# An encoder layer on eight cores: the mixer's and FFN's matmuls in four column tiles during attention, and the convolution's inputs copied out of PSUM by VectorE

### What does this kernel compute?

```python
# x (16, 2048, 1024) float32; width 1024, FFN width 2816
u = rms_norm(h, norm_mix)
q, k, v, xl, gl = split(u @ w_in)                 # 512 | 128 | 128 | 512 | 512
q = rope(rms_norm(q)); k = rope(rms_norm(k))      # 8 query heads, 2 kv heads of 64
attn_out = softmax(q k^T / 8) v                   # no mask, all 2048 keys
xc = depthwise_conv4(xl)                          # taps at -1, 0, +1, +2
y = rg_lru(xc, forward) + rg_lru(xc, backward)    # sigmoid gates and a linear scan, both ways
lru_out = y * gelu(gl)
h = h + concat(rms_norm(attn_out), rms_norm(lru_out)) @ w_out
u = rms_norm(h, norm_ffn)
h = h + (silu(u @ w_gate) * (u @ w_up)) @ w_down
```

### What does the change do?

While attention runs (up to the last `pv`, the flag `narrow`), each 128-column matmul of `out`, `gu` and `dn` becomes four matmuls of 32 columns into the four column tiles that `pv` uses too. The same products are summed in the same banks. The input projections `pj` stay as they were. The copy of positions 6 to 9 becomes an item `xe` of VectorE, costed at 0.7 us where the copy on ScalarE was 0.6, so the planner works out a new order for all engines; the semaphore `staged` becomes two.

```diff
+    "xe": ("DVE", 0.7)                                  # in KINDS; RANK: 'xe': 1
...
+def evicted(pos):
+
+    return "xe" if 6 <= pos < 10 else "ev"
...
-            add("ev", g, pos)
+            add(evicted(pos), g, pos)
...
-                return [(q_sq, qk_no(g, pos) + 1), (q_nm, 2 * qk_no(g, pos) + 2)] if pos < 6 else [(staged, 8 * g + pos - 5)]
+                return [(q_sq, qk_no(g, pos) + 1), (q_nm, 2 * qk_no(g, pos) + 2)] if pos < 6 else [staged(g, pos)]
...
+            def dense(out, w, rhs, start, stop):
+                if not narrow:
+                    return mm(out, lhsT=w, rhs=rhs, start=start, stop=stop)
+                for f in range(4):
+                    ins = mm(out[32 * f:32 * f + 32, :], lhsT=w[:, 32 * f:32 * f + 32], rhs=rhs, start=start, stop=stop)
+                return ins
+
+            narrow = True
...
                     ins.then_inc(weighed, 2)
+                    narrow = i < NSEQ * NSTEP - 1
...
-                        ins = mm(out, lhsT=wr[w_slot[n]][:, k, :], rhs=mx[:, k, :], start=k == 0, stop=k == 7)
+                        ins = dense(out, wr[w_slot[n]][:, k, :], mx[:, k, :], k == 0, k == 7)
...
-                        ins = mm(out, lhsT=wr[w_slot[n]][:, k, :], rhs=u2T[:, k, :], start=k == 0, stop=k == 7)
+                        ins = dense(out, wr[w_slot[n]][:, k, :], u2T[:, k, :], k == 0, k == 7)
...
-                        ins = mm(out, lhsT=wdb[d_slot[n]][:, f, :], rhs=ffT[:, 11 * hf + f, :],
-                                 start=hf == 0 and f == 0, stop=hf == 1 and f == 10)
+                        ins = dense(out, wdb[d_slot[n]][:, f, :], ffT[:, 11 * hf + f, :], hf == 0 and f == 0, hf == 1 and f == 10)
...
-                        q.at(act(out=stg[m % 4], in_=src, func=AF.Copy if pos < 10 else AF.Gelu_apprx_tanh)).then_inc(staged, 1)
+                        q.at(act(out=stg[m % 4], in_=src, func=AF.Gelu_apprx_tanh)).then_inc(staged_g, 1)
...
+                elif kind == "xe":
+                    pos = item[2]
+                    m = 8 * g + pos - 6
+                    q.wait_ge(stg_out[m % 4], 16 * (m // 4))
+                    q.wait_ge(proj, 14 * g + PJ_ORDER.index(pos) + 1)
+                    q.at(engine.tensor_copy(out=stg[m % 4], in_=bank(bank_of[("pj",) + item[1:]]))).then_inc(staged_x, 1)
```

More of the change, by code:

```diff
@@ L109 @@
 }
-RANK = {'xss': 0, 'pj': 6.5, 'qy': 1.15, 'qz': 2, 'score': 1, 'pv': 2.5, 'gate': 2, 'mss': 0.58, 'hss': 3.5, 'out': 3.99, 'gu': 8, 'dn': 5.5, 'xsq': 4.95, 'xr': 3.0, 'ev': 1, 'qr': 0, 'exp': 2, 'tanh': 2, 'decay': 4, 'root': 5.59, 'mr': 2.65, 'hr': 0.43, 'hsq': 3.5, 'gt': 2.76, 'u': 3.83, 'qm': 0.58, 'rot': 1, 'o': 0.94, 'sums': 3.0, 'tap': 5.5, 'gx': 2.5, 'rx': 3, 'scan': 0.5, 'lro': 6.03, 'att': 2.5, 'msq': 2, 'mnm': 0.5, 'ra': 0.5, 'hadd': 1, 'u2': 2, 'gs': 0, 'ff': -0.09, 'hd': 1.89, 'st': 1.6, 'tap0': 1.5, 'cast': 1.26, 'square': 0, 'both': 2.87, 'wcast': 1.47, 'hs': 3.85, 'x': -0.03, 'rope': 1.44, 'q': -0.52, 'sl': 0.5, 'os': 2.2, 'rs': 1.74, 'cl': -0.19, 'zg': 0, 'lrs': 6.4, 'rec': 4.55, 'res': -1.97, 'attl': 2.0}
+RANK = {'xss': 0, 'pj': 6.5, 'qy': 1.15, 'qz': 2, 'score': 1, 'pv': 2.5, 'gate': 2, 'mss': 0.58, 'hss': 3.5, 'out': 3.99, 'gu': 8, 'dn': 5.5, 'xe': 1, 'xsq': 4.95, 'xr': 3.0, 'ev': 1, 'qr': 0, 'exp': 2, 'tanh': 2, 'decay': 4, 'root': 5.59, 'mr': 2.65, 'hr': 0.43, 'hsq': 3.5, 'gt': 2.76, 'u': 3.83, 'qm': 0.58, 'rot': 1, 'o': 0.94, 'sums': 3.0, 'tap': 5.5, 'gx': 2.5, 'rx': 3, 'scan': 0.5, 'lro': 6.03, 'att': 2.5, 'msq': 2, 'mnm': 0.5, 'ra': 0.5, 'hadd': 1, 'u2': 2, 'gs': 0, 'ff': -0.09, 'hd': 1.89, 'st': 1.6, 'tap0': 1.5, 'cast': 1.26, 'square': 0, 'both': 2.87, 'wcast': 1.47, 'hs': 3.85, 'x': -0.03, 'rope': 1.44, 'q': -0.52, 'sl': 0.5, 'os': 2.2, 'rs': 1.74, 'cl': -0.19, 'zg': 0, 'lrs': 6.4, 'rec': 4.55, 'res': -1.97, 'attl': 2.0}
 KB = {"x": 512, "rope": 512, "q": 128, "os": 256, "sl": 16, "rs": 16, "cl": 512, "zg": 512, "lrs": 256, "rec": 512, "res": 2048,
@@ L271, in after @@
         return [("rot", g, pos)]
-    if kind == "ev":
+    if kind in ("ev", "xe"):
         m = 8 * g + item[2] - 6
@@ L275, in after @@
     if kind == "st":
-        return [("ev",) + item[1:]]
+        return [(evicted(item[2]),) + item[1:]]
     if kind == "q":
@@ L599, in freed_by @@
     if kind == "pj":
-        return ("qm" if item[2] in QK else "ev",) + item[1:]
+        return ("qm" if item[2] in QK else evicted(item[2]),) + item[1:]
     if kind == "gate":
@@ L624, in frees @@
         return [item]
-    return [item] if kind == "ev" and item[2] not in QK else []
+    return [item] if kind == "xe" or kind == "ev" and item[2] not in QK else []
 def place(plan):
@@ L868, in build @@
         x_sq, x_ss, x_rs, x_u = signal("x_sq"), signal("x_ss"), signal("x_rs"), signal("x_u")
-        proj, v_out, staged = signal("proj"), signal("v_out"), signal("staged")
+        proj, v_out, staged_x, staged_g = signal("proj"), signal("v_out"), signal("staged_x"), signal("staged_g")
         q_sq, q_ss, q_rs, q_nm, q_pm, q_rt = (signal("q_" + n) for n in ("sq", "ss", "rs", "nm", "pm", "rt"))
@@ L883, in qk_no, with staged @@
             return 5 * g + (0 if pos == 0 else pos - 1)
+        def staged(g, pos):
+            return (staged_x, 4 * g + pos - 5) if pos < 10 else (staged_g, 4 * g + pos - 9)
         def gate_no(s, cc, n, q, b):
@@ L1430, in _ @@
                     dst = (xl_d[s][fc - 6] if fc < 10 else gl_d[s][fc - 10])[:, c * 512:c * 512 + 512]
-                    q.wait_ge(staged, m + 1)
+                    q.wait_ge(*staged(g, item[2]))
                     starts(q.at(engine.dma_start(out=dst, in_=stg[m % 4])), stg_out[m % 4])
```

### What does the profiler show before the change?

The page is one execution under the profiler, slowest core; times in us unless marked ns, Lnnn a source line. Parts: engine busy times, 40 slices in busy tenths (PEclk is TensorE's granted clock), DMA queues, the critical chain, the costliest instruction groups (busy, mean ns, idle before and its releaser), DMA issues.

```text
span 1894.8 us, 28059 instructions; the slowest of 8 cores (1874.8 to 1894.8 us)
## 1 busy us (share of the span) xinstructions
PE 1723.1 (91%) x10256; PEld 674.9 (36%) x10256; DVE 950.0 (50%) x1237; ACT 1097.0 (58%) x1371; POOL 260.2 (14%) x295
## 2 busy tenths in 40 slices
PE   5899868855798889899998999999999999999997
PEld 2344323211232223233332333344444444444443
DVE  2455575665637466363254532576744565444331
ACT  3677999997667987986769876553221131130110
POOL 2223333542001111200001100130000000000000
PEclk9999988877999999999999999999999999999999
DMA  9797699798554446463443553576896675755622
GB/s 193 179 222 208 150 178 161 143 133 163 172 146 111 121 113 187 119 192 112 125 129 111 177 152 99 149 223 224 233 292 192 188 237 151 228 166 170 180 62 83
DMA packets 146402, 311.50 MB, mean 164 GB/s; under 512 B 20416, under 2 KB 28864, under 8 KB 145600
## 3 DMA queue, kind: packets, MB, share of 16 engines
q1 hardware_dynamic: 130832, 248.22, 45.6%
q0 software_dynamic: 15440, 61.49, 16.0%
HBM read 282.64 MB, written 70.12 MB: 186 GB/s over the span
## 4 chain that ended last, share of the span: by engine, by line
PE 70%; ACT 10%; DMA 10%; issue 4%; DVE 4%; SPq 2%; POOLq 0%; POOL 0%; DVEq 0%; ACTq 0%
PE ps_all L1094 29%; PE ps_all L1104 14%; PE ps_all L1014 7%; PE ps_all L1086 5%; PE ps_all L1042 5%; PE ps_all L1058 4%; ACT arena L1163 4%; DMA arena<-xT 4%; DMA arena<-rs_d 2%; PE ps_all L1064 2%; DMA lr_d<-arena 2%; DMA arena<-gl_d 1%; ACT arena L1175 1%; ACT L1163 1%; PE ps_all L1073 1%
## 5 line engine op out<-in xcount | busy, mean ns | idle before, releaser
L1094 PE MATMUL ps_all<-arena 128*128 128x512 bf16 x2816 | 637.4, 382 | 12.2 <-DVE arena L1374 11.1
L1163 ACT ACTIVATE arena<-ps_all 128x1024 bf16<-128x1024 f32 x512 | 499.2, 1031 | 112.0 <-PE ps_all L1042 110.0
L1094 PEld LDWEIGHTS ps_all<-arena 128*128 128x128 bf16 x2816 | 266.3, 98 | 371.5 <-issue 71.2
L1215 ACT ACTIVATE arena<-ps_all 128x512 f32<-128x512 f32 x176 | 105.4, 599 | 407.7 <-PE ps_all L1094 407.6
L1104 PE MATMUL ps_all<-arena 128*128 128x512 bf16 x1408 | 311.7, 379 | 0.1
L1374 DVE SCALAR_TENSOR_TENSOR arena<-arena,ps_all 128x512 f32<-128x512 f32 x176 | 120.7, 686 | 288.2 <-ACT arena L1215 288.1
L1042 PE MATMUL ps_all<-arena 64*128 64x512 bf16 x1024 | 171.2, 396 | 85.8 <-ACT arena L1163 84.9
L1014 PE MATMUL ps_all<-arena 128*128 128x512 bf16 x832 | 205.2, 394 | 6.2 <-DVE arena L1241 2.3
L1104 PEld LDWEIGHTS ps_all<-arena 128*128 128x128 bf16 x1408 | 135.5, 98 | 170.6 <-issue 11.6
L1058 PE MATMUL ps_all<-arena 128*32 128x512 bf16 x2048 | 165.7, 402 | 14.2 <-DVE arena L1271 13.7
L1381 DVE SCALAR_TENSOR_TENSOR arena<-arena,ps_all 128x512 bf16<-128x512 f32 x176 | 120.9, 687 | 111.3 <-PE ps_all L1094 108.1
(11 more groups left out here) (75 smaller groups left out, 1449.9 us busy)
## 6 DMA issues: line engine op xcount, KB each, us to landing
arena<-wg_s SPq DMA_DIRECT2D x176, 256.0 KB, 2.8
arena<-wu_s SPq DMA_DIRECT2D x176, 256.0 KB, 2.9
arena<-wd_s SPq DMA_DIRECT2D x128, 352.0 KB, 3.5
arena<-xT SPq DMA_DIRECT2D x64, 512.0 KB, 8.7
arena<-wo_s SPq DMA_DIRECT2D x64, 256.0 KB, 3.9
outT<-arena POOLq DMA_DIRECT2D x64, 256.0 KB, 3.3
xl_d<-arena POOLq DMA_DIRECT2D x32, 256.0 KB, 5.8
gl_d<-arena POOLq DMA_DIRECT2D x32, 256.0 KB, 9.6
```

The source lines that it names most:

```text
L1094: ins = mm(out, lhsT=wr[w_slot[n]][:, k, :], rhs=u2T[:, k, :], start=k == 0, stop=k == 7)
L1163: q.at(act(out=Pb[i % NPB], in_=bank(pair(i)[0], 1024), func=AF.Exp, scale=0.125)).then_inc(exped, 1)
L1215: q.at(act(out=tg[f % (RING_LATE[2] if late else RING_EARLY[2])], in_=bank(bank_of[("gu", g, item[2], 0)]), func=AF.Tanh, scale=0.5)).then ...
```

### What were the times without the change?

| the profiled execution | |
|---|---|
| its own time, and its span (slowest core) | 1896.42 us, 1894.8 us |
| TensorE (PE) busy, L1086 + L1094 + L1104 | 1723.1 us (91%); 114.8 + 637.4 + 311.7 us |
| ScalarE (ACT) busy, of it the exponentials L1163 | 1097.0 us (58%); 499.2 us |
| VectorE (DVE) busy | 950.0 us (50%) |
| chain that ended last, by engine | PE 70%, ACT 10%, DMA 10%, issue 4%, DVE 4% |

### Faster or slower?

Run time went up by 1.3%.

The changed kernel took 1918.07 us (median of 4 runs, 1917.14 to 1918.92) where the kernel before took 1893.43 beside it. The ratio is 1.0126, 95% interval 1.0103 to 1.0148: slower by 24 to 25 us, outside the forecast's range and on the other side.

The account below looks back on a forecast made before the run. The prediction took TensorE to set the time from about 490 us and ScalarE to be the fuller engine before. Column tiles 7 us and copies 6 us gave 1893 - 7 - 6 = 1880 us, range 1862 to 1897.

Parts of the forecast that it names:

- 5 us either way: Whole kernel: the planner's new order, from ranks fitted to the old one, may move the time by 5 us either way.
- slower narrow groups: Attention cycles: a narrow group takes 0.222 us against 0.216 for a full matmul; 8 give back about 0.05 us a cycle.
- 7 of its 12 us: Column tiles, 460 to 1080 us: 120 cycles at 0.1 us give 12 us at most; 7 us kept.
- 120 cycles: 460 to 1080 us: of 172 cycles, about 120 pay, since scores wait 33.0 us and L1094 11.6 us.
- The strongest way to the other side: Narrow `out`, `gu`, `dn`: issue at 0.25 us a group would cost 45 us against 13 won, 1925 us; slower overall 0.17.
- The relief of ScalarE: 32 copies of 0.597 us leave ScalarE, 19 us in all, half where it is the limit; a third counted, 6 us.

### Why was the prediction wrong?

The forecast was 1880 us, in the range 1862 to 1897; the change measured 1918.07 against 1893.43 us.

**The main cause is the planner's new order.** The change gave 32 copies out of PSUM to VectorE, and this made the planner work out every engine's order anew. With that order alone, full matmuls, and ScalarE copying as before, the kernel took 1928.97 us where the kernel before took 1891.9, a ratio of 1.0172 (1.0127 to 1.0218). With the copies on VectorE and the old order it took 1893.48 us (1.0002). The prediction gave the new order 5 us either way and no term in its sum. This is the step that failed: the order cost 28 to 32 us with VectorE copying (1924.0 us) and 33 to 37 with ScalarE copying.

**Where the order loses.** In the changed kernel attention has started 94.5 steps at 500 us instead of 114.5, and the first output projection begins 14 us later (medians of the cores). TensorE idles 48.3 us instead of 34.2 between 400 and 500 us. In that stretch its granted clock on the slowest core was 0.62 instead of 0.84, with TensorE busy for 47.5 us instead of 61.1. Over the whole kernel, with the new order and full matmuls, TensorE idles 26.9 us more than before and takes 6.5 us longer for the same matmuls (on the cores whose records are complete), with a granted clock of 0.86 instead of 0.89 in the first 500 us.

**One part of it is measured.** The new order starts three conversions of `w_down` beside a load and a store of the recurrence, and these land after 24.1 and 39.1 us instead of 3.8 and 2.5. SyncE, which issues in order, stands until that store has landed, and the recurrence's last block starts 24 us late. With the new order, full matmuls and the last eleven conversions back behind their old neighbours the kernel took 1914.13 us, against 1924.0 with them early: 10 of some 30 us (8 by the ratios, 7 by the span of the median core). With the held loads moved ahead of the blocked one instead it took 1923.68 us; the last load of the convolution's input then landed late itself, after 23.8 us instead of 7.9. The Trainium skill ("DMA: Bandwidth & Descriptors", section "SWDGE vs HWDGE vs iDMA") says that each DMA engine takes turns between the queues that software and hardware feed. The trace agrees by the number of packets: from 365 to 385 us, while the late store was under way, the hardware and the software queue started 84 and 86 packets in the first 5 us, then 86 and 88, 53 and 55, 33 and 34. From 340 to 370 us they had 292 and 288, where before they had 849 and 324. Equal turns are not equal time: in these 30 us a packet of the software queue took 1.34 us on average (a tenth of them over 4.8 us) and one of the hardware queue 0.26 us, so the software queue held 80.3% of the 16 engines' time and the hardware queue 15.6%. That is how a hardware-fed store comes to wait for software-fed conversions; it is read from these counts, and no run changed the packets.

The other 20 us stay open in detail. The new order puts 100 instead of 113 attention steps ahead of the first output projection, and with the conversions late TensorE still idles 17.1 us more than before (181.0 against 163.9 us), 9.5 of them between 400 and 500 us, and is busy 8.5 us longer. By an estimate from the timeline, six pairs of steps more behind that point cost TensorE 6 x 1.3 = 8 us (scores 0.54, `pv` 0.44, sums 0.32). No run moved the steps alone, so this is argued and not shown.

**The column tiles: right mechanism, gain sized too low.** The prediction said that the change from the narrow matmuls of attention's sums to the full ones behind them costs 0.1 us, and that it goes away when these are narrow too. It did: from the sums to the next matmul the time fell from 0.32 to 0.22 us, and the cycle of attention steps and one projection fell from 3.13 to 3.02. The Trainium skill ("TensorEngine Tiling (Array Packing)", section "Key Properties") says that changing the tiling mode drains TensorE, and the trace agrees with 0.10 us a change. The prediction then took off 0.05 us a cycle for slower narrow groups, 6 us in 120 cycles, and kept 7 of its 12 us where 12 - 6 is 6. That term was zero: 32 narrow matmuls take 1.83 us to the next start, as 8 full ones did. The column tiles alone made the kernel 12 to 14 us faster (1880.1 us against 1891.9, ratio 0.9926, interval 0.9891 to 0.9960), near the 12 us that 120 cycles give. It is TensorE's busy time that shrank, by 13.8 us.

**The strongest way to the other side did not happen.** It was that four times the instructions could not be fed at the pace of one full matmul. They were, through the 5192 narrow matmuls between 460 and 1080 us. The result came out slower by the step that the prediction had held small.

**The relief of ScalarE was worth nothing.** The prediction counted 6 us for the 32 copies of 0.6 us, because ScalarE was 90% busy between 200 and 430 us; it put half of the copies there, and the traces have 12 of the 32 between 200 and 460 us. With them on VectorE and the order kept, ScalarE was busy 12.5 us less in the first 200 us and 4 us less in the next 100 (medians), and the ratio was 1.0002. A high busy share was taken for a limit; part of ScalarE's freed time is seen as waiting, such as 5.2 us that one group of its activations waited for TensorE between 200 and 400 us, where it had waited 0.1.

The parts add up roughly. The column tiles alone took 0.9926 of the time and the copies with the new order 1.0148; the product is 1.0073, and the two together measured 1.0126, within the parts' intervals at their upper ends. In the new order the column tiles move the last step by 8.7 us (1240.1 to 1231.4), less than the 12.8 us in the old one, though TensorE's busy time falls by 14.1 us (1723.3 to 1709.2) there too.

### What carries over to other kernels?

Where a planner fixes the order, a small change of an item's engine or cost is two changes: the one meant, and a new order. Time them apart, by relabelling items in the old plan and by running the new plan with the old engines. Price a narrow tile from the step between unlike neighbours in the timeline, and expect the gain only where TensorE sets the cycle. Ahead of a critical load or store, look at what bulk transfers the order starts just before it.

### What did the runs show of the hardware that was not expected?

- Four 32-column matmuls side by side, with their four weight loads, kept pace with one 128-column matmul: 32 in 1.83 us against 8 in 1.83 us, both at a granted clock of 1.00 from 862 to 869 us (column tiles alone, and the kernel before).
- A 256 KB store that lands in 2.5 us took 39.1 us, and a 513 KB load 24.1 instead of 3.8, with five bulk conversions of 512 and 704 KB from GpSimd's queue issued in the same 30 us. With the conversions issued later, none of the 704 KB ones in that stretch, the two took 10.5 and 5.5 us.
- With both kinds of queue backed up, they moved packet for packet (33 to 86 packets in 5 us on the hardware queue, one or two more on the software queue), whatever the packets' length: 1.34 us on average against 0.26, and so 80.3% against 15.6% of the engines' time.
